# Linear attention: the first chunk's decay totals, exponent, queries and keys issued inside the gate projection; block scores of the samples taken sample by sample

**Profiler page.** The page is one execution under the profiler, slowest core; times in us unless marked ns, Lnnn a source line. Parts: engine busy times, 40 slices in busy tenths (PEclk is TensorE's granted clock), DMA queues, the critical chain, the costliest instruction groups (busy, mean ns, idle before and its releaser), DMA issues. The chain is left out here.

```text
span 4039.4 us, 64008 instructions
## 1 busy us (share of the span) xinstructions
PE 3489.2 (86%) x22287; PEld 3282.6 (81%) x22287; DVE 1353.9 (34%) x2028; ACT 1344.8 (33%) x2211; POOL 1483.8 (37%) x964
## 2 busy tenths in 40 slices
PE   5988887898088888799999998798997899999997
PEld 4966665898058777799999997788886799999997
DVE  3034442001003445443343332043345344343342
ACT  2134442000003443244344442233323244344442
POOL 2300001332403222246666664122222256666663
PEclk8978887899569999899999999899999899999998
DMA  1400001785200001134444443101111134444443
GB/s 71 129 17 0 0 0 48 258 266 164 78 11 32 32 32 58 59 99 139 137 138 149 144 151 106 48 28 39 51 38 54 58 114 133 138 140 133 143 137 124
DMA packets 158153, 372.99 MB, mean 92 GB/s; under 512 B 22410, under 2 KB 78026, under 8 KB 156316
## 3 DMA queue, kind: packets, MB, share of 16 engines
q1 hardware_dynamic: 116828, 310.96, 23.9%
q10 hardware_dynamic: 29440, 32.78, 2.5%
q0 software_dynamic: 11776, 27.80, 2.1%
HBM read 352.76 MB, written 22.89 MB: 93 GB/s over the span
## 5 line engine op out<-in xcount | busy, mean ns | idle before, releaser
L493 POOL TENSOR_TENSOR back_WL<-back_RAW,back_WH 128x1024 fp32r<-128x1024 f32 (+1 forms) x408 | 956.1, 2350 | 679.3 <-ACT back_WH L594 678.2
L532 PE MATMUL PS<-back_TH,back_WH 128*128 128x344 f32 x2112 | 676.9, 321 | 13.9 <-DVE back_TL L703 13.9
L532 PE MATMUL PS<-back_TL,back_WH 128*128 128x344 f32 x2112 | 674.7, 319 | 0.0
L532 PE MATMUL PS<-back_TH,back_WL 128*128 128x344 f32 x2112 | 674.4, 319 | 0.0
L594 ACT ACTIVATE back_WH<-back_RAW 128x1024 fp32r<-128x1024 f32 (+1 forms) x408 | 421.6, 1033 | 523.2 <-DMA back_RAW<-in_w 350.7
L532 PEld LDWEIGHTS PS<-back_TH,back_WH 128*128 128x128 f32 x2112 | 397.9, 188 | 15.6 <-issue 15.6
L532 PEld LDWEIGHTS PS<-back_TL,back_WH 128*128 128x128 f32 x2112 | 398.0, 188 | 0.0
L532 PEld LDWEIGHTS PS<-back_TH,back_WL 128*128 128x128 f32 x2112 | 397.8, 188 | 0.0
L741 DVE TENSOR_TENSOR back_HL<-back_TMP,back_HH 128x344 f32 x132 | 323.1, 2447 | 126.5 <-ACT back_HH L607 126.5
L1076 PE MATMUL PS<-layer_XH,layer_WH 128*128 128x344 f32 x960 | 325.9, 339 | 32.8 <-POOL layer_WL L1026 28.5
L532 PE MATMUL PS<-back_HH,back_WH 128*128 128x344 f32 x1056 | 338.4, 320 | 0.0
(11 more groups left out here) (365 smaller groups left out, 6079.3 us busy)
## 6 DMA issues: line engine op xcount, KB each, us to landing
back_RAW<-in_w SPq DMA_DIRECT2D x360, 512.0 KB, 3.3
layer_AR<-in_cmp SPq DMA_DIRECT2D x192, 128.0 KB, 4.3
layer_AR<-in_cmp POOLq DMA_DIRECT2D x192, 128.0 KB, 4.1
back_RAW<-in_w SPq DMA_DIRECT2D x48, 384.0 KB, 3.1
layer_AR<-in_cmp ACTq DMA_DIRECT2D x128, 128.0 KB, 4.1
layer_WR<-in_w_even SPq DMA_DIRECT2D x54, 256.0 KB, 2.8
layer_WR<-in_w_odd SPq DMA_DIRECT2D x50, 256.0 KB, 2.9
XT<-in_xT SPq DMA_DIRECT2D x4, 1032.0 KB, 7.8
```

Source lines behind the costliest of these rows:

```text
L493: pool.tensor_tensor(lo, raw, hi.bitcast(F32), ALU.subtract).then_inc(wl_ready, 1)
L532: mm = pe.matmul(m.PS[:, bank, 0:CH], wgt[:, t % RING, w], tok[:, k0 + k], start=(k0 + k + n == 0), stop=(last and n == 2 and k == kt - 1))
```

**Timings so far.**

| what | value |
|---|---|
| median of 3 runs | 4044.45 us (4039.71 to 4048.02) |
| the profiled execution's own time | 4041.04 us |
| its span, first to last instruction | 4039.4 us |
| mean granted clock of TensorE, of full speed | 0.914 |
| TensorE busy | 3489.2 us |
| busy time of VectorE, ScalarE, GpSimd | 1353.9, 1344.8, 1483.8 us |

**Task.**

```python
def chunk_gla(q, k, v, logf, s0):      # per chunk of tokens
    b = jnp.cumsum(gi, axis=1)
    dec = jnp.exp(jnp.where(causal, b[:, :, None] - b[:, None, :], -jnp.inf))
    a = jnp.einsum('bthk,bshk,btshk->bhts', qi, ki, dec)
    o = einsum('bthk,bhkv->bthv', qi * jnp.exp(b), S) + einsum('bhts,bshv->bthv', a, vi)
    S = jnp.exp(bl)[..., None] * S + einsum('bshk,bshv->bhkv', ki * jnp.exp(bl[:, None] - b), vi)
...
# HGRN2: f = lb + (1 - lb) * sigmoid(p); logf = log(f); k = 1 - f
# GLA:   logf = log_sigmoid(a1 @ wa2 + ba) / 16
# selected blocks, per sample and key group: kg = ks[idx]; ss = einsum('gqrd,gqkld->grqkl', qb, kg) * scale - alibi
```

**Modification.** In linear attention `sums(0)`, `expo(0)`, `queries(0)` and `keys(0)` are issued inside the gate projection: in GLA between its two gate tiles, in HGRN in the middle of its one gate tile, for which the turns of f come ahead of the gate, and with them the wait for the logarithm of f. `sums(1)` follows the gate and comes ahead of the turns of v. GpSimd's `keys(0)` comes ahead of the split of the next head's first tile. VectorE's `queries(1)` moves behind the first chunk's mask product. In both layers the wait for the last head's turned output to be read comes ahead of the gate tiles.

In the selection the fetch loops are written out, with one pair of semaphores for each sample; TensorE waits for a sample's blocks and takes its scores, for each key group the first half and then the second.

```diff
@@ -1041,9 +1041,10 @@
             def head(h, more):
                 for pos in GATES:
                     lower(h, pos)
+                keys(h, 0)
                 if more:
                     lower(h + 1, 0)
-                for c in range(QT):
+                for c in range(1, QT):
                     keys(h, c)
                     if more and c == 4:
                         lower(h + 1, 1)
...
+            def natural(h, n):
+
+                src = fT if n < NLN else vT[:, (n - NLN) // 2]
+                if n >= 2:
+                    pe.wait_ge(nat_read, h * NNAT + n - 1 + ONE)
+                if NLN <= n < 2 * NLN:
+                    pe.wait_ge(lnl_ready, h * NLN + n - NLN + 1 + ONE)
+                for c in range(4):
+                    j = n % 2 * 4 + c
+                    mm = turn(m.PS[:, 6 + n % 2, c * P:(c + 1) * P], src[:, j * P:(j + 1) * P])
+                mm.then_inc(nat_ready, 1)
+
...
-                for pos in GATES:
-                    tile(h, pos)
                 pe.wait_ge(turn_read, h * 3 * VT + ONE)
-                if not gla:
+                if gla:
+                    tile(h, NEARLY)
+                    sums(h, 0)
+                    tile(h, NEARLY + 1)
+                else:
                     pe.wait_ge(lf_ready, h + 1 + ONE)
-                for n in range(NNAT):
-                    src = fT if n < NLN else vT[:, (n - NLN) // 2]
-                    if n == NLN:
-                        evacuated(pe, h, ORDER.index(1 + VT))
-                    if n >= 2:
-                        pe.wait_ge(nat_read, h * NNAT + n - 1 + ONE)
-                    if NLN <= n < 2 * NLN:
-                        pe.wait_ge(lnl_ready, h * NLN + n - NLN + 1 + ONE)
-                    for c in range(4):
-                        j = n % 2 * 4 + c
-                        mm = turn(m.PS[:, 6 + n % 2, c * P:(c + 1) * P], src[:, j * P:(j + 1) * P])
-                    mm.then_inc(nat_ready, 1)
+                    for n in range(NLN):
+                        natural(h, n)
+                    for j in range(3):
+                        piece(h, NEARLY, j)
+                    pe.wait_ge(nat_read, h * NNAT + NLN + ONE)
+                    sums(h, 0)
+                    for j in range(3, 6):
+                        piece(h, NEARLY, j)
+                sums(h, 1)
+                evacuated(pe, h, ORDER.index(1 + VT))
+                for n in range(NLN, NNAT):
+                    natural(h, n)
...
                 pe.wait_ge(nat_read, (h + 1) * NNAT + ONE)
-                pe.wait_ge(lnl_ready, (h + 1) * (NLN or 1) + ONE)
                 pe.wait_ge(smp_step, h * 4 + 2 + ONE)
                 evacuated(pe, h, ORDER.index(0))
 
             def sums(h, c):
+                if c == 0:
+                    pe.wait_ge(lnl_ready, (h + 1) * (NLN or 1) + ONE)
                 pe.wait_ge(ex_ready, h * QT + c + ONE)
                 if c >= 2:
                     pe.wait_ge(s_ready, h * (QT + 1) + c - 1 + ONE)
...
             def steps(h, more):
-                sums(h, 0)
-                sums(h, 1)
                 for c in range(QT):
...
+            def expo(h, c):
+                act.wait_ge(sums_ready, h * QT + c + 1 + ONE)
+                act.wait_ge(qs_ready, (h * QT + c) * 2 + ONE)
+                act.wait_ge(ks_ready, h * QT + c + ONE)
+                act.activation(XF, b_x[:, 0:(LEVELS + 2) * P], ACT.Exp).then_inc(ex_ready, 1)
+
...
-                act.wait_ge(turn_read, h * 3 * VT + ONE)
-                for pos in GATES:
-                    evac_then(h, pos, (h, pos + 1) if pos + 1 < NTL else (h + 1, 0) if more else None)
-                for n in range(NNAT):
+                def natural(n):
                     act.wait_ge(nat_ready, h * NNAT + n + 1 + ONE)
                     b, v = n % 2, (n - NLN) // 2
                     dst = LNH[:, b * 4:(b + 1) * 4] if n < NLN else VN[:, b * 4:(b + 1) * 4, v * P:(v + 1) * P]
                     act.activation(dst, m.PS[:, 6 + b, :].rearrange("p (a b) -> p a b", a=4), ACT.Copy)\
                        .then_inc(nat_read, 1)
+
+                act.wait_ge(turn_read, h * 3 * VT + ONE)
+                following = (h + 1, 0) if more else None
+                if gla:
+                    evac_then(h, NEARLY, (h, NEARLY + 1))
+                    expo(h, 0)
+                    evac_then(h, NEARLY + 1, following)
+                else:
+                    for n in range(NLN):
+                        natural(n)
+                    evac(h, NEARLY, 0)
+                    expo(h, 0)
+                    evac(h, NEARLY, 1)
+                    if more:
+                        upper(*following)
+                    evac(h, NEARLY, 2)
+                for n in range(NLN, NNAT):
+                    natural(n)
                 if gla:
                     act.wait_ge(ln_step, h * 3 + 3 + ONE)
                     act.activation(FS, FS, ACT.Exp).then_inc(fs_ready, 1)
 
...
-                expo(0)
                 for c in range(QT):
                     if c + 1 < QT:
-                        expo(c + 1)
+                        expo(h, c + 1)
...
+            def queries(h, c):
+                dve.wait_ge(ex_ready, h * QT + c + 1 + ONE)
+                dve.tensor_copy(DEC[:, c:c + 1], EX[:, 0, P - 1:P]).then_inc(qs_ready, 1)
+                if c >= 2:
+                    dve.wait_ge(o_ready, h * QT + c - 1 + ONE)
+                dve.tensor_tensor(QS[:, c % 2], EX[:, 0:LEVELS + 1],
+                                  bc(qT[:, c * P:(c + 1) * P].unsqueeze(1), LEVELS + 1, P),
+                                  ALU.mult).then_inc(qs_ready, 1)
+
...
+                evacuated(dve, h, ORDER.index(0))
+                queries(h, 0)
                 dve.wait_ge(smp_turned, h + 1 + ONE)
                 dve.tensor_copy(KS8, m.PS[0:NB, 2, 0:P]).then_inc(smp_step, 1)
...
-                evacuated(dve, h, ORDER.index(0))
                 dve.tensor_tensor(QM, bc(qT[:, SEQ:TOK].unsqueeze(1), NB, NB), m.eye8[:], ALU.mult).then_inc(smp_step, 1)
                 dve.wait_ge(pst_out, h * 16 + ONE)
                 dve.memset(S[:, 0], 0.0).then_inc(s_ready, 1)
...
-                queries(0)
-                queries(1)
                 for c in range(QT):
...
                     if c >= 1:
                         state(c - 1)
-                        if c + 1 < QT:
-                            queries(c + 1)
+                    if c + 1 < QT:
+                        queries(h, c + 1)
...
-        blocks_in = sem("blocks_in")
-        pool_in = sem("pool_in")
+        blocks_in = [sem(f"blocks_in{b}") for b in range(NB)]
+        pool_in = [sem(f"pool_in{b}") for b in range(NB)]
...
-            with eng.Fori(0, NB) as b:
+            for b in range(NB):
                 for n in range(0, len(slots), 4):
                     some = slots[n:n + 4]
-                    rows = [eng.value_load(m.IDX[0:1, ds(b * (G * TOPK) + slot, 1)]) for slot in some]
+                    rows = [eng.value_load(m.IDX[0:1, b * (G * TOPK) + slot:b * (G * TOPK) + slot + 1]) for slot in some]
                     for slot, row in zip(some, rows):
                         g, s = divmod(slot, TOPK)
                         half = slice(s % 2 * DH, s % 2 * DH + DH)
-                        eng.dma_start(m.KVG[half, ds(b, 1), g, s // 2], d["slc"][ds(row, 1), g]
+                        eng.dma_start(m.KVG[half, b:b + 1, g, s // 2], d["slc"][ds(row, 1), g]
                                       .rearrange("n p c -> p n c"))\
-                            .then_inc(pool_in if eng is nc.gpsimd else blocks_in, 16)
+                            .then_inc((pool_in if eng is nc.gpsimd else blocks_in)[b], 16)
...
-            pe.wait_ge(blocks_in, 20 * NB * 16)
-            pe.wait_ge(pool_in, 10 * NB * 16)
             pe.wait_ge(idx_ready, 2)
-            for half in range(2):
-                rows = slice(half * DH, (half + 1) * DH)
-                for n in range(NBG16):
+            for n in range(NBG16):
+                if n % G == 0:
+                    pe.wait_ge(blocks_in[n // G], 20 * 16)
+                    pe.wait_ge(pool_in[n // G], 10 * 16)
+                for half in range(2):
+                    rows = slice(half * DH, (half + 1) * DH)
                     mm = pe.matmul(m.PS[0:ROWS, 2 + half, :].rearrange("p (a b) -> p a b", b=BLK),
                                    m.QM[rows, n * ROWS:(n + 1) * ROWS], m.KVG[rows, n // G, n % G, :, 0:BLK],
                                    start=(n == 0), stop=(n == NBG16 - 1))
```

More of the change, by code:

```diff
@@ L1296, in steps @@
             def steps(h, more):
[L1297 to L1301, removed]
                 def out(c):
@@ L1426, in steps @@
             def steps(h):
[L1427 to L1433, removed]
-                                      ALU.mult).then_inc(qs_ready, 1)
                 def state(c):
```

**After the run.** The edit saved 1.8% of the run time.

The changed kernel takes 3972.97 us (median of 4 runs, 3968.60 to 3975.39) against 4045.13 us for the kernel before in the same rounds (4 runs). The ratio is 0.9822, 95% interval 0.9805 to 0.9839: 72 us less, where 76 were forecast. The profiled execution took 3968.60 us with a span of 3966.9.

What follows compares the result with a forecast made beforehand. TensorE, busy 86% of the span, was taken as the bound, so only its idle time or uncovered half-clock work saves time. 36.0 + 9 + 8.7 - 0.4 + 23 = 76 from 4041.04 gives 3965, range 3946 to 3988.

Steps and rivals of the forecast that it cites:

- Block scores, -36: Selection: scores taken sample by sample under the fetch, halves paired, leave 3.6 us of 39.6; gain 36.0.
- The 1.8: Selection, last sample's scores: by the skill page's clock rule the four pairs take about 1.8 us, 1.8 better than forecast.
- Fetch, -9: Selection: straight code drops 72 register operations per queue and eight loop ends; 6.9 to 10.6 us, taken as 9.
- The rival of a fetch that gets no shorter: Selection: something behind the sequencers sets the pace, only the scores' 36 remain: 3974; chance 0.13.
- HGRN, -2.9 a head for three heads and +0.4 for the last: HGRN linear attention: -10.5 behind the gate, +7.6 ahead; 8.7 us saved in three heads, 0.4 lost in the last.
- the terms at the gate: HGRN heads one to three: 5.4 us instead of 15.9 behind the gate; ahead, sums 1.3, turns 0.9, wait 3.7.
- the clock term: HGRN, ahead of the gate: half clock behind the new wait for the logarithm costs 1.7 us, bounds 0 and 3.4.
- The chunk loop takes the gain back: Linear attention rival: levels(1) waits for exponent 1, keys and queries, losing 3 us a head for six heads: 3983; chance 0.17.
- the cover: HGRN chunk loop: queries(1) ends 8.9 us behind the gate, levels(1) is due at 10.1; 1.2 spare, gone in last heads.
- one of the signs that the prediction named as showing it wrong: Chunk loop: levels(1) having idle time of more than 1 us ended by VectorE or GpSimd.
- GLA, -23: GLA linear attention: net -6.5 us a head, three times 19.5, and -3.5 in the last head; sum 23.
- Gate to turn 6.67 for 7.0: GLA heads: the stretch behind the gate was forecast to take 7.0 us instead of 14.0.

Runs made afterwards that it cites:

- the run with the sample turns first: Changed kernel with a third of HGRN's gate tile ahead of the turns awaiting the logarithm, and in both layers samples' turns ahead of values' turns: 3945.69 us.

**Why the prediction was right, and where not.**

That the sum came within 4 us is in part luck: the selection and GLA gave 3.8 and 3.5 more than forecast, HGRN 4.4 less, and the MLP took 6.5 that the sum did not hold.

- **Block scores, -36: right.** The time behind SyncE's last issue fell from 41.1 (1149.04 - 1107.93) to 5.40 (1099.86 - 1094.46). The tail of 3.68 is the 3.6 of four pairs at half clock. The 1.8 that the prediction worked out by the Trainium skill, page "TensorE: Matmul & The Clock Gate", section "The HAM clock gate", did not come.
- **Fetch, -9: too small, 13.0 measured.** The step that was too small counted only the 72 register operations ahead of the groups and the loop ends. The register operation that goes with each issue became shorter too, and on SyncE the issue as well: 80 x (69 - 37) and 80 x (492 - 468) ns, an estimate of 2.6 + 1.9 us from the medians, about the missing 4. The rival of a fetch that gets no shorter was wrong, though the time landed next to its 3974.
- **HGRN, -2.9 a head for three heads and +0.4 for the last: the terms at the gate were right, the sum was not.** Behind the gate 5.04 stood for 5.4, the wait 3.85 for 3.7, and a head without the extra stretch won 3.6. What failed is the clock term: it took half clock only behind the new wait. A second stretch behind the chunk loop, 3.7 us where it occurs (105.9 - 102.2), is not behind any new idle time. In this pair of traces the layer won 3.9, over all traces 0.4, where 8.3 had been forecast.
- **The chunk loop takes the gain back:** not in heads one to three. In the second HGRN head queries(1) end at 1319.67 and levels(1) start at 1321.04, a cover of 1.4 where 1.2 was worked out. In the two last heads the prediction had said that the cover is gone and then counted nothing. There levels(1) wait 2.17 for the queries, which is one of the signs that the prediction named as showing it wrong. Levels(1) and levels(2) of the last HGRN head, before, after, and in the run with the sample turns first:

```profile
1584.11 1.80 PE L1140 MATMUL PS<-layer_AR 128*128 128x128 f32 x14
...
1590.94 1.83 PE L1140 MATMUL PS<-layer_AR 128*128 128x128 f32 x14 [1.32 <-DVE layer_AR L1432]
```
```profile
1527.44 2.34 PE L1156 MATMUL PS<-layer_AR 128*128 128x128 f32 x14 [2.17 <-DVE layer_AR L1429]
...
1536.51 1.83 PE L1156 MATMUL PS<-layer_AR 128*128 128x128 f32 x14 [1.32 <-DVE layer_AR L1429]
```
```profile
1504.20 1.83 PE L1158 MATMUL PS<-layer_AR 128*128 128x128 f32 x14 [2.18 <-DVE layer_AR L1431]
...
1511.06 1.83 PE L1158 MATMUL PS<-layer_AR 128*128 128x128 f32 x14 [1.32 <-DVE layer_AR L1431]
```

  Up to the start of levels(1) nothing is given back: from levels(0) it is 5.87 us (1527.44 - 1521.57), and before 5.94 (1584.11 - 1578.17). The half clock behind the wait costs 2.2: from levels(1) to levels(2) it is 9.07 instead of 6.83, and 6.86 in the third run, which has the same wait and then full clock. In GLA's last head that step is 8.27 instead of 7.40. So the wait that the rival named was there in two heads of eight, and with its half clock it took back 2.2 and 0.9, not 3 us a head in six.
- **GLA, -23: right.** 26.5 in this pair; over the eight traces with this GLA order the layer takes 564.7 to 574.9, 571.0 in the mean, 24.6 less. Gate to turn 6.67 for 7.0.
- **What the sum did not hold:** 6.5 us in a stage that the diff doesn't touch. A changed arrival time redraws which of two neighbouring operations starts first. The kernel before had drawn well in three of four places, and the changed kernel badly in both of the second MLP.

**What to carry to other kernels.**

Where the diff interleaves matmuls on different halves of the partitions, look for a place in the old trace where they already meet: its records give the price of a pair. When an edit trades a stall behind a stage for one ahead of it, count the half clock at the stall and allow for one elsewhere in the loop; better, split the covering work so that neither stall is left. Before a few microseconds are put down to an edit, compare stages over several traces, since untouched stages here differed by 9 us.

**What was not expected of the hardware.**

- 23 us of unbroken matmuls on one 64 x 64 part stayed at granted clock 0.50, while the same matmuls with the two halves side by side had reached 1.00 some 7 us after their start (1104 against 1097.12). In the kernel before, the second half's records, alone on their part as well, ran at 1.00 behind the place where the halves met (columns as under the MLP):

```profile
1136.90:1148.90 12.00, 12.00 (x30) 1.00 0.00 0
```

- The same instructions behind the same 0.54 us of idle time ran at 1.00 in one head and 0.67 in the next.
- A VectorE operation of 0.51 us took 2.65 when GpSimd's subtraction had started 0.43 us ahead of it (3427.78 and 3428.21).
- With a constant destination address a DMA issue took as long as before on GpSimd (516 ns in both kernels), but the register operation that goes with it fell from 79 to 46 ns.
